# Two tiles instead of one merged and routed before the gathers, and the other three as one group under them, in a two-layer trunk kernel

## The chip, the core and the metric

The kernel runs on one core of a Trainium2 chip. The metric is the device time in microseconds (us) of one execution. Everything is float32 except two small mask operands.

## What is computed

Five tiles of 128 tokens (tile 0 is the context prompt, tiles 1 to 4 are the latent grid) of width 1024 go through two layers. Each layer has an attention-like sub-layer (three branches, merged by gates, then an output projection) and a product-key expert sub-layer. The reference, cut to what matters here:

```python
def layer(x, cond, lw, rope, ctx_cache):
    sh1, sc1, g1, sh2, sc2, g2 = jnp.split(jax.nn.silu(cond) @ lw['w_mod'] + lw['b_mod'], 6, axis=-1)
    h = rmsnorm(x, lw['g_attn_norm']) * (1 + sc1) + sh1
    mix, new_ctx = branches(h, lw, rope, ctx_cache)
    x = x + g1 * mix
    h = rmsnorm(x, lw['g_ffn_norm']) * (1 + sc2) + sh2
    x = x + g2 * peer(h, lw['w_pq'], lw['peer_keys'], lw['peer_u'], lw['peer_v'])

def one(hb):
    q = (hb @ w_pq).reshape(t, P_HEADS, 2, P_QDIM // 2)
    sc = jnp.einsum('thpd,hpkd->thpk', q, keys)
    sv, si = lax.top_k(sc, P_TOPK)
    cand = (sv[:, :, 0, :, None] + sv[:, :, 1, None, :]).reshape(t, P_HEADS, P_TOPK * P_TOPK)
    ...
    cv, ci = lax.top_k(cand, P_TOPK)
    ...
    gate = jax.nn.softmax(cv, axis=-1)
    act = jax.nn.gelu(jnp.einsum('thkd,td->thk', u_tab[eidx], hb))
    return jnp.einsum('thk,thkd->td', gate * act, v_tab[eidx])
```

`branches` computes the heads and the chunk branch, weights each projected branch by its gate and applies `w_out`; `one` is `peer` for a tile of 128 tokens. Each token takes 8 x 16 = 128 experts, each a row of 2 x 1024 numbers of a table in HBM.

## The kernel before

The program is a list of items, ITEMS, made by `schedule()`. Every engine walks the same list in order and does its own part of each item, and semaphores join them, so the list is the order on PE, DVE, ACT and SP alike. A layer has two stages.

**The front.** Norms and input projections of all tiles (`norm_and_inputs`), then `attention` of tile 0, then `merge` and `route` of tile 0 alone, then `attention` of tiles 1 to 4. A head of `attention` is: scores on PE (L888), their maximum on DVE (L1346), the exponential on ACT (L1069), transposes (L900) and the product with the values (L913) on PE. Where `attention` is given a list `among`, it deals the items of that list out evenly behind the heads.

**The slots.** A tile has 128 slots, one per chosen expert, so a layer has 640. Slot n is a gather of 128 rows of 8 KB (1 MB, POOL, L724) into one of the buffers `ring`, a dot product on DVE (item `E`, L1455), three small activations on ACT (`Ea`, L1116 to L1122), and four matmuls of 64 x 64 on PE (`Emm`, L985) that give the buffer free for the next gather. There are 11 buffers; six are there from the start, the others lie on memory that the merging still uses, and `RELEASE` says behind which item each comes in. `merge` and `route` of tiles 1 to 4 are cut into small pieces (`pieces`) and laid under the slots by `Line.spread(a, b, items)`, which spaces them from slot a to slot b by the rough costs of `cost`.

**Merging and routing a group.** `merge` (per group of tiles) runs over six column blocks: for every tile the gate logits (L751, 8 matmuls of 128 x 512) and the branch projection (L936, 4 matmuls); then the transposes `mT` (L942), the output projection `o` (L949, 16 matmuls per tile), the second norm `n2` (DVE) and the transposes `hT2` (L793). `route` runs over 16 query parts: `pq` (L961, 8 matmuls with 128 columns per tile of the group), `sc` (L969) and `tk1` on DVE, the top 16 of 128 keys per tile (L1183 to L1190). `choose` of a tile is 24 `tk2` items on DVE in four turns of six (L1417 to L1440), which turn the two top-16 lists into the expert numbers and gates, and two closing items.

**Weights.** 30 weight blocks of 1 MB (12 for the gates, 6 for the projections, 4 for the output, 8 for `pq`) are loaded by SP for each group, through a ring of three units; a unit is loaded again when its last matmul is done. With the groups below, a layer loads them three times:

```python
GROUPS = {0: (0,), 1: (1, 2), 2: (3, 4)}
```

**Modulation rows.** The rows scale, shift and gate of each sub-layer come out of `mod` items, go to HBM and come back broadcast to 128 partitions (`rows1`, `rows2`). The norm vector is loaded broadcast too (L653, L660), and DVE makes (1 + scale) * g of it (L1284, L1385).

Of the kernel before, what the change touches and what calls it, by code (L numbers as in the profile page):

```python
# [5 lines left out]
ALU = mybir.AluOpType  # L6
# [3 lines left out]
U32 = mybir.dt.uint32  # L10
# [169 lines left out]
GROUPS = {0: (0,), 1: (1, 2), 2: (3, 4)}  # L180
# [242 lines left out]
RELEASE = {6: lambda l: ("pq", l, 1, 15), 7: lambda l: ("pq", l, 2, 15), 8: lambda l: ("o", l, NT - 1, 1),  # L423
           9: lambda l: ("sc", l, 2, 15), 10: lambda l: ("n2", l, NT - 1)}
# [17 lines left out]
for _e, (_l, _t) in enumerate(ETILES):  # L442
    if _t >= 3:
        assert PLACE[("tk2", _l, _t, 0, 0)] > PLACE[("Emm", SLOTS * (_e - 1) - 1)]
    assert PLACE[("tkg", _l, _t)] < PLACE[("E", SLOTS * _e)]


def build(nc, ins, outs):
    with ExitStack() as ctx:
# [45 lines left out]
        grow1 = at(16384, D)  # L495
# [11 lines left out]
        modrow = lambda c, g: arena[32 * g:32 * g + 2, 256 * c:256 * (c + 1)]  # L507

# [10 lines left out]
        merged = lambda t: scr(0, D) if t == 0 else at(8192 + D * GROUPS[GROUP_OF[t]].index(t), D)  # L519
        sg = lambda j, t: scr(1024 + 512 * (j % 2), 512) if t == 0 else at(18432 + 512 * (j % 2), 512)  # L520
        pqb = lambda gid, q: scr(2048 + P * (q % 2), P) if gid == 0 else at(17408 + 256 * (q % 2), 256)
        scb = lambda gid, q: scr(2304 + P * (q % 2), P) if gid == 0 else at(17920 + 256 * (q % 2), 256)
        rows2 = [[at((13442, 12288)[c] + D * j, D) for j in range(3)] for c in range(2)]
        gnorm = [scr(3088, D), at(20480, D)]
        keys = [a.rearrange("p (q n) -> p q n", q=16) for a in (scr(4112, 2048), at(15360, 2048))]
# [3 lines left out]
        index = lambda t: (zt(0)[:, 1536:1664] if t == 0 else at(22016 + P * (t % 2), P)).bitcast(U32)  # L529
        gate = lambda t: zt(0)[:, 1664:1792] if t == 0 else at(22272 + P * (t % 2), P)  # L530
# [69 lines left out]
        def _(sp):  # L600
# [8 lines left out]
            for item in ITEMS:  # L609
# [18 lines left out]
                elif kind == "bmod":  # L628
                    if l:

                        for half in range(2):
                            sp.wait_ge(mod_stored[half], 64)
                        sp.wait_ge(*ready("tkg", l - 1, 1))
                        sp.wait_ge(dot_done, SLOTS)
                    for g in range(4):
                        src = row("b_mod", l).rearrange("a (n g j) -> a n g j", g=4, j=P)[:, :, g, :].partition_broadcast(2).rearrange("p a n j -> p (a n) j")
                        sp.dma_start(arena[32 * g:32 * g + 2, 0:1536].rearrange("p (n j) -> p n j", j=P), src).then_inc(bmod_in, 16)
                elif kind == "modst":
# [6 lines left out]
                elif kind == "rows1":  # L645
# [7 lines left out]
                    sp.dma_start(grow1, to_all(row("g_norm", l)[:, 0:D])).then_inc(rows1_in, 16)  # L653
                elif kind == "rows2":
                    c = item[2]
                    sp.wait_ge(mod_stored[1], 64 * (l + 1))
                    sp.wait_ge(*ready("om", l, (0, NT - 1)[c], 1))
                    for j, k in enumerate((2, 4, 3)):
                        sp.dma_start(rows2[c][j], to_all(modd[l][c:c + 1, k * D:(k + 1) * D])).then_inc(rows2_in, 16)
                    sp.dma_start(gnorm[c], to_all(row("g_norm", l)[:, D:2 * D])).then_inc(rows2_in, 16)  # L660
# [20 lines left out]
                elif kind == "keys":  # L681
# [887 lines left out]
```

## Time and profile before

| | |
|---|---|
| time, median of 3 runs | 5152.53 us (5148.38 to 5156.72) |
| span of the profiled execution | 5145.4 us |
| PE busy | 3978.3 us (77%) |
| DVE busy | 2905.9 us (56%) |
| ACT busy | 1635.7 us (32%) |
| data moved by DMA | 1640.19 MB, mean 319 GB/s |
| mean granted TensorE clock | 0.853 of full |

The profiled execution has no time of its own beside its span; the span runs from the first to the last instruction, and the three runs lie 3.0 to 11.3 us above it, the median 7.1 us.

The layers show as two like halves. Layer 0's first dot product of a slot starts at 729.8 us and its last at 2625.3 us; layer 1's first starts at 3298.6 us. In the front the DMA engines are mostly idle and PE is busy; in the slots the DMA engines are nearly full, and PE carries the merging too for the first 320 slots. A matmul of this source appears in the profile as two records.

### The profile page before, as it was taken

The page shows a single profiled execution, that of the slowest core. Times are in us where ns is not written, and L with a number is a line of the kernel's source. Part 1 is how long each engine was busy: PE and PEld are TensorE (multiplying, and loading weights), DVE is VectorE, ACT ScalarE, POOL GpSimd, SP SyncE. Part 2 cuts the span into 40 slices and gives each one's busy share as a digit, 9 for nine tenths or more (in the row PEclk, how much of TensorE's full clock was granted, in tenths as well). Part 3 has the DMA queues.
Part 4 walks back from the last instruction along what each step waited for, and adds up shares of the span by engine and source line. Part 5 has one row for each costly group of instructions (what it writes and reads, how often), then busy time and mean ns, then how long its engine had stood idle before and what let it go on. Part 6 is the DMA issues. An engine that isn't in the chain of part 4 may idle for free.

```text
span 5145.4 us, 62465 instructions
## 1 busy us (share of the span) xinstructions
PE 3978.3 (77%) x20366; PEld 1626.3 (32%) x20366; DVE 2905.9 (56%) x6315; ACT 1635.7 (32%) x4867; POOL 1556.1 (30%) x1453
## 2 busy tenths in 40 slices
PE   5988899778887666666679889997788887666666
PEld 3555653332223211111134556533322232111111
DVE  3543544675666676654445434446756667766544
ACT  0211542223333333333322115422233333333333
POOL 0210012233334444343312100132333344444432
PEclk8989999988999977666779899998889998677666
DMA  7126049899999999999941260498899999999998
GB/s 281 48 78 236 7 167 399 344 339 372 421 406 409 420 421 421 421 421 421 421 183 48 99 221 1 179 398 340 341 373 421 411 409 413 421 421 421 421 421 357
DMA packets 232449, 1640.19 MB, mean 319 GB/s; under 512 B 26688, under 2 KB 28864, under 8 KB 36800
## 3 DMA queue, kind: packets, MB, share of 16 engines
q0 software_dynamic: 184320, 1342.26, 63.8%
q1 hardware_dynamic: 47808, 293.94, 15.0%
q8 instruction: 166, 2.72, 0.2%
q14 instruction: 155, 1.27, 0.1%
HBM read 1632.82 MB, written 3.28 MB: 318 GB/s over the span
## 4 chain that ended last, share of the span: by engine, by line
PE 37%; DMA 35%; DVE 17%; issue 5%; ACT 4%; DVEq 2%; POOL 1%; SPq 0%; ACTq 0%; POOLq 0%
DMA arena<-in_experts,arena 30%; PE ps L751 12%; PE ps L985 8%; DVE sq L1455 6%; DMA front<-in_experts,arena 3%; PE ps L936 3%; PE ps L961 3%; DMA arena<-in_weights 2%; PE ps L888 2%; PE ps L949 2%; PE ps L913 2%; PE ps L900 1%; ACT arena L1122 1%; DVE arena L1185 1%; DVE negm L1346 1%
## 5 line engine op out<-in xcount | busy, mean ns | idle before, releaser
L985 PE MATMUL ps<-arena 64*64 64x512 f32 x9040 | 1569.3, 777 | 828.2 <-ACT arena L1122 813.5
L724 POOL DMA_INDIRECT arena<-in_experts,arena x1130 | 1261.1, 1116 | 2774.9 <-PE ps L985 1891.6
L1455 DVE CUSTOM_DVE_ANT_0 sq<-arena 128x1024 f32<-128x1024 f32 x1130 | 1386.1, 1227 | 909.4 <-DMA arena<-in_experts,arena 831.3
L985 PEld LDWEIGHTS ps<-arena 64*64 64x64 f32 x9040 | 312.8, 156 | 1923.1 <-issue 1900.5
L1116 ACT ACTIVATE arena<-arena 128x1 f32<-128x1 f32 x1280 | 258.4, 202 | 2073.9 <-DVE arena L1455 2058.2
L751 PE MATMUL ps<-arena 128*128 128x512 f32 (+3 forms) x1920 | 819.3, 574 | 21.9 <-DMA arena<-in_weights 20.0
L1122 ACT ACTIVATE arena<-ident,arena 128x128 f32<-128x128 f32 x1280 | 513.9, 402 | 91.8 <-issue 3.4
L751 PEld LDWEIGHTS ps<-arena 128*128 128x128 f32 x1920 | 360.3, 195 | 467.5 <-issue 427.0
L1118 ACT ACTIVATE arena<-arena 128x1 f32<-128x1 f32 x1280 | 376.7, 294 | 92.1 <-issue 5.2
L961 PE MATMUL ps<-arena 128*128 128x256 f32 (+1 forms) x1536 | 349.3, 372 | 6.3 <-issue 2.3
L961 PEld LDWEIGHTS ps<-arena 128*128 128x128 f32 x1536 | 251.7, 199 | 183.4 <-issue 150.5
L985 PE MATMUL ps<-front,arena 64*64 64x512 f32 x1200 | 210.6, 776 | 110.4 <-ACT arena L1122 106.3
L1455 DVE CUSTOM_DVE_ANT_0 sq<-front,arena 128x1024 f32<-128x1024 f32 x150 | 184.0, 1227 | 107.9 <-DMA front<-in_experts,arena 96.5
L724 POOL DMA_INDIRECT front<-in_experts,arena x150 | 156.7, 1045 | 282.1 <-PE ps L985 277.2
L936 PE MATMUL ps<-arena 128*128 128x512 f32 x480 | 230.1, 609 | 0.0
L1346 DVE TENSOR_REDUCE negm<-ps 128x1 f32<-128x768 f32 (+4 forms) x160 | 118.5, 744 | 188.7 <-PE ps L888 132.1
L888 PE MATMUL ps<-arena 96*128 96x512 f32 (+7 forms) x576 | 202.1, 464 | 4.7 <-ACT arena L1058 2.4
L706 POOL TENSOR_SCALAR ss<-ss 128x1 f32<-128x1 f32 (+2 forms) x84 | 32.2, 383 | 490.6 <-DVE ss L1268 263.1
L1069 ACT ACTIVATE arena<-ps,negm 128x768 f32<-128x768 f32 (+4 forms) x160 | 116.9, 731 | 196.6 <-DVE negm L1346 196.1
L949 PE MATMUL ps<-arena 128*128 128x512 f32 x320 | 160.4, 638 | 2.3 <-issue 2.3
L1183 DVE MAX8 arena<-arena 128x8 f32<-128x128 f32 (+1 forms) x240 | 81.3, 339 | 128.0 <-ACT arena L1099 113.3
L900 PE MATMUL ps<-ident,arena 128*128 128x128 f32 x704 | 112.9, 287 | 51.7 <-ACT arena L1069 50.2
(159 smaller groups left out, 3039.4 us busy)
## 6 DMA issues: line engine op xcount, KB each, us to landing
arena<-in_weights SPq DMA_DIRECT2D x242, 1024.0 KB
arena<-in_experts,arena POOLq DMA_INDIRECT x1130
arena<-mod_rows SPq DMA_DIRECT2D x24, 512.0 KB, 7.1
arena<-in_weights SPq DMA_DIRECT2D x8, 576.0 KB
arena<-in_keysT SPq DMA_DIRECT2D x4, 1024.0 KB, 12.9
arena<-in_g_norm SPq DMA_DIRECT2D x6, 512.0 KB, 9.4
arena<-in_weights SPq DMA_DIRECT2D x4, 768.0 KB
arena<-in_weights SPq DMA_DIRECT2D x6, 512.0 KB
```

The costliest lines, as they stand in the source:

```text
L724: pool.indirect_dma_start(out=ring[BUF[n]], out_offset=None, in_=ins["experts"], in_offset=bass.IndirectOffsetOnAxis(ap=index(t)[:, slot:s ...
L751: last = MM(dst[:, 0:cols], lhs[:, k, :], w[:, k % 4, :], start=k == 0, stop=k == DK - 1)
L888: last = MM(dst[:, c * P:(c + n) * P + sink], q, run[0:w, g, ks[c] * P:(ks[c] + n) * P + sink], start=True, stop=not masks)
L936: last = MM(dst, oT(t)[:, 4 * (bc // 2) + k, :], w[:, k, :], start=k == 0, stop=k == 3)
L949: last = MM(dst, merged(t)[:, k * P:(k + 1) * P], w[:, k % 4, :], start=k == 0, stop=k == DK - 1)
L961: last = MM(out, w[:, q % 2 * 8 + k, :], hT_of(ts)[:, :, k, :], start=k == 0, stop=k == DK - 1)
L985: last = MM(acc[h][to:to + 64, c * 512:(c + 1) * 512], diag[n % 4][lo:lo + 64, lo:lo + 64], ring[BUF[n]][lo:lo + 64, D + c * 512:D + (c + ...
L1116: A(gel[:, c:c + 1], dots[:, c:c + 1], ACT.Gelu_apprx_tanh)
L1118: A(wts[:, c:c + 1], gel[:, c:c + 1], ACT.Copy, scale=gate(n // SLOTS % NT)[:, s:s + 1])
L1122: A(diag[n % 4], ident[:], ACT.Copy, scale=wts[:, c:c + 1]).then_inc(diag_done, 1)
L1346: V.tensor_reduce(negm[:, c:c + 1], psum(item)[:, 0:n], AX.X, ALU.max, negate=True).then_inc(max_ready, 1)
L1455: V.tensor_tensor_reduce(out=sq[:], in0=ring[BUF[n]][:, 0:D], in1=h2_of_slot(n), scale=1.0, scalar=0.0, op0=ALU.mult, op1=ALU.add, accum_o ...
```

## The change

Tiles 0 and 1 form the group that is merged and routed in the front, behind the attention of both; tiles 2, 3 and 4 form one group under the slots. The choosing of tiles 0 and 1 is dealt out among the heads of tiles 2 to 4 (before: that of tile 0 among the heads of tiles 1 to 4), and tile 2 is chosen inside the routing of its group, in the place of tile 1. The memory plan, the releases of the buffers and the points at which rows and keys are loaded follow. The norm vector is folded into the scale rows before these go to HBM, on rows of two partitions, so its broadcast loads and the two wide DVE operations on it are gone.

```diff
-GROUPS = {0: (0,), 1: (1, 2), 2: (3, 4)}
+GROUPS = {0: (0, 1), 1: (2, 3, 4)}
...
-        s += attention(l, (0,)) + [("rows2", l, 0), ("keys", l, 0)]
-        s += merge(l, 0) + route(l, 0) + [("sink", l, 1)]
-        s += attention(l, (1, 2, 3, 4), choose(l, 0)) + [("rows2", l, 1), ("keys", l, 1), ("g2", l, 0)]
+        s += attention(l, (0, 1)) + [("rows2", l, 0)]
+        s += merge(l, 0) + [("keys", l, 0)] + route(l, 0) + [("sink", l, 1)]
+        s += attention(l, (2, 3, 4), choose(l, 0) + choose(l, 1)) + [("rows2", l, 1), ("keys", l, 1), ("g2", l, 0)]
         line = Line()
         line.slots(l)
-        line.spread(-3, 118, pieces(merge(l, 1) + route(l, 1, 1)))
-        line.spread(140, 236, choose(l, 2))
-        line.spread(118, 320, pieces(merge(l, 2) + route(l, 2)))
-        line.spread(322, 372, choose(l, 3))
+        line.spread(-3, 248, pieces(merge(l, 1) + route(l, 1, 2)))
+        line.spread(258, 340, choose(l, 3))
         if l == 0:
             line.spread(400, 630, mod_items(1))
-        line.spread(390, 490, choose(l, 4))
+        line.spread(350, 450, choose(l, 4))
...
-RELEASE = {6: lambda l: ("pq", l, 1, 15), 7: lambda l: ("pq", l, 2, 15), 8: lambda l: ("o", l, NT - 1, 1),
-           9: lambda l: ("sc", l, 2, 15), 10: lambda l: ("n2", l, NT - 1)}
+RELEASE = {6: lambda l: ("pq", l, 1, 15), 7: lambda l: ("pq", l, 1, 15), 8: lambda l: ("o", l, NT - 1, 1),
+           9: lambda l: ("sc", l, 1, 15), 10: lambda l: ("n2", l, NT - 1)}
...
                     for g in range(4):
                         src = row("b_mod", l)...
                         sp.dma_start(arena[32 * g:32 * g + 2, 0:1536]..., src).then_inc(bmod_in, 16)
+                        src = row("g_norm", l)...
+                        sp.dma_start(arena[32 * g:32 * g + 2, 1536:2048]..., src).then_inc(bmod_in, 16)
...
-                sp.dma_start(grow1, to_all(row("g_norm", l)[:, 0:D])).then_inc(rows1_in, 16)
...
+                    if item[2] == 0:
+                        sp.wait_ge(*full("o", l, 1, 1))
                     sp.dma_start(keys[item[2]], ...)
...
+                    elif c in (1, 4):
+                        dve.drain()
+                        for g in range(4):
+                            row = modrow(c, g)[:, b % 2 * P:(b % 2 + 1) * P]
+                            last = STT(row, row, 1.0, normrow(c, g)[...], ALU.add, ALU.mult)
...
-                        for c in range(2):
-                            STT(scale1[c], scale1[c], 1.0, grow1, ALU.add, ALU.mult)
-                        dve.drain()
```

How the instructions move, at three places. First DVE among the heads of layer 0, before: L1346 is the maximum of a head, L1431 to L1440 are pieces of a choosing.

```order
L1346 TENSOR_REDUCE negm<-ps 128x1 x2
L1431 TENSOR_TENSOR arena<-arena,iota 128x512
L1433 TENSOR_TENSOR arena<-arena 128x512
L1435 TENSOR_REDUCE arena<-arena 128x32
L1346 TENSOR_REDUCE negm<-ps 128x1 x3
L1431 TENSOR_TENSOR arena<-arena,iota 128x512
L1433 TENSOR_TENSOR arena<-arena 128x512
L1435 TENSOR_REDUCE arena<-arena 128x32
L1438 SCALAR_TENSOR_TENSOR arena<-arena 128x32
```

And now, among the heads of tile 2 (L1180 to L1187 and L1418 to L1426 are the pieces; the line numbers of the changed kernel are a few lower):

```order
L1346 TENSOR_REDUCE negm<-ps 128x1
L1180 MAX arena<-arena 128x8
L1182 MAX_INDEX arena<-arena 128x8
L1183 MATCH_REPLACE sq<-arena 128x256
L1185 MAX arena<-sq 128x8
L1187 MAX_INDEX arena<-arena,sq 128x8
L1346 TENSOR_REDUCE negm<-ps 128x1
L1418 TENSOR_TENSOR arena<-arena 128x32
L1419 TENSOR_SCALAR arena<-arena 128x32
L1420 TENSOR_SCALAR arena<-arena 128x32
L1422 CAST arena<-arena 128x64
L1346 TENSOR_REDUCE negm<-ps 128x1
```

Two or three maxima in a row stood between two pieces; now a piece stands behind every maximum, 52 items over 48 heads instead of 26 over 64.

Second, PE at the first slots, where L985 is the four matmuls of a slot, L751 and L936 the gates and projections of the merging, before:

```order
L751 MATMUL ps<-arena 128x512 x8
L936 MATMUL ps<-arena 128x512 x4
L985 MATMUL ps<-arena 64x512 x4
L751 MATMUL ps<-arena 128x512 x4
L985 MATMUL ps<-arena 64x512 x4
L751 MATMUL ps<-arena 128x512 x2
L985 MATMUL ps<-arena 64x512 x4
L751 MATMUL ps<-arena 128x512 x2
L985 MATMUL ps<-arena 64x512 x4
```

And now, the same with L982, L748 and L933:

```order
L748 MATMUL ps<-arena 128x512 x8
L982 MATMUL ps<-arena 64x512 x4
L933 MATMUL ps<-arena 128x512 x2
L982 MATMUL ps<-arena 64x512 x4
L933 MATMUL ps<-arena 128x512 x2
L982 MATMUL ps<-arena 64x512 x4
L748 MATMUL ps<-arena 128x512 x2
L982 MATMUL ps<-arena 64x512 x4
L748 MATMUL ps<-arena 128x512 x2
```

Two matmuls of the merging stand between two slots nearly everywhere, where two and four alternated. In the list of items the merging under the slots ended at slot 60 for tiles 1 and 2 (their routing at 116) and at 240 for tiles 3 and 4 (318); now that of tiles 2 to 4 ends at slot 136 and their routing at 246. There were six buffers up to slot 116, seven up to 242, nine up to 320 and then eleven; now there are six up to slot 139, eight up to 242 and then eleven.

Third, PE in the front from the transposes of the merged rows to the first query parts, before:

```order
L942 MATMUL ps<-ident,arena 128x128 x8
L949 MATMUL ps<-arena 128x512 x16
L793 MATMUL ps<-ident,arena 128x128 x8
L961 MATMUL ps<-arena 128x128 x16
L969 MATMUL ps<-arena 128x128
L961 MATMUL ps<-arena 128x128 x8
```

And now:

```order
L939 MATMUL ps<-ident,arena 128x128 x16
L946 MATMUL ps<-arena 128x512 x32
L790 MATMUL ps<-ident,arena 128x128 x16
L958 MATMUL ps<-arena 128x256 x16
L966 MATMUL ps<-arena 128x128 x2
L958 MATMUL ps<-arena 128x256 x8
L966 MATMUL ps<-arena 128x128 x2
```

The output projection has 32 matmuls instead of 16, a query part keeps its 8 matmuls but with 256 columns instead of 128. Ahead of these rows the gates and projections of a column block stand twice, once for each tile. SP issues 60 weight blocks fewer over the program, 200 instead of 260.

## Rows read from the trace of the kernel before

**Rows 1.** the page's first line

```profile
span 5145.4 us, 62465 instructions
```

**Rows 2.** busy time of each engine by stretch, in us, then clock, DMA share, GB/s

```profile
core 0: us, PE busy (x) PEld busy (x) DVE busy (x) ACT busy (x) POOL busy (x), PEclk, DMA share, GB/s
...
473.10:513.00 39.90, 37.60 (x289) 34.80 (x290) 22.18 (x113) 7.78 (x31) 0.00 (x0) 0.96 0.54 185
...
566.00:720.00 154.00, 142.09 (x1120) 100.55 (x1119) 82.41 (x167) 84.72 (x162) 1.10 (x1) 1.00 0.01 3
729.80:962.00 232.20, 220.42 (x840) 74.10 (x840) 104.56 (x174) 63.02 (x200) 64.75 (x61) 0.98 0.98 396
962.00:1165.00 203.00, 146.03 (x768) 73.04 (x768) 157.01 (x480) 58.23 (x198) 62.19 (x56) 0.84 0.89 334
1165.00:1587.00 422.00, 355.00 (x1564) 112.28 (x1564) 262.66 (x520) 142.23 (x446) 159.87 (x142) 0.93 0.98 399
```

**Rows 3.** the same view for the gather's dot product L1455, two records per slot

```profile
729.80:962.00 232.20, 76.53 (x124) 0.98 0.98 396
962.00:1165.00 203.00, 68.00 (x110) 0.84 0.89 334
1165.00:1587.00 422.00, 172.04 (x279) 0.93 0.98 399
1587.00:1766.00 179.00, 78.72 (x129) 0.98 1.01 421
...
4410.00:4733.00 323.00, 158.03 (x256) 0.71 1.01 421
```

**Rows 4.** groups of PE by line, 729 to 962 us

```profile
L985 PE MATMUL ps<-arena 64*64 64x512 f32 x408 | 56.0, 622 | 6.9 <-ACT arena L1122 6.9
```

**Rows 5.** timeline of PE in the slots: start, length

```profile
871.07 1.09 PE L985 MATMUL ps<-arena 64*64 64x512 f32 x8
872.09 1.98 PE L936 MATMUL ps<-arena 128*128 128x512 f32 x4
```

**Rows 6.** the chain that ended last, front of layer 0: start, length

```profile
378.43 10.80 DMA arena<-in_weights
...
402.28 6.87 PE ps L751 x16
409.14 3.43 PE ps L936 x8
...
447.43 13.98 PE ps L949 x32
...
478.72 2.06 PE ps L961 x16
481.14 2.06 PE ps L961 x16
```

**Rows 7.** timeline of PE after the last output projection of tile 0

```profile
470.05 1.94 PE L793 MATMUL ps<-ident,arena 128*128 128x128 f32 x8 [8.65 <-DVE arena L1401]
```

**Rows 8.** timeline of DVE under the slots of layer 1

```profile
3621.38 0.29 DVE L1183 MAX8 arena<-arena 128x8 f32<-128x128 f32 x1
...
3623.32 1.23 DVE L1455 CUSTOM_DVE_ANT_0 sq<-arena 128x1024 f32<-128x1024 f32 x1 [0.16 <-issue]
...
3624.69 1.23 DVE L1455 CUSTOM_DVE_ANT_0 sq<-arena 128x1024 f32<-128x1024 f32 x1
...
3632.48 0.69 DVE L1417 TENSOR_TENSOR arena<-arena 128x512 f32<-128x512 f32 x1
...
3648.65 1.23 DVE L1455 CUSTOM_DVE_ANT_0 sq<-arena 128x1024 f32<-128x1024 f32 x1 [0.16 <-issue]
```

**Rows 9.** groups by line over the heads of tiles 2 to 4

```profile
L1346 DVE TENSOR_REDUCE negm<-ps 128x1 f32<-128x768 f32 (+2 forms) x48 | 41.7, 869 | 51.2 <-PE ps L888 44.0 <-PE ps L893 5.8
```

**Rows 10.** timeline of DVE at layer 1's start

```profile
2642.35 2.36 DVE L1284 SCALAR_TENSOR_TENSOR arena<-arena 128x1024 f32<-128x1024 f32 x2
```

**Rows 11.** timeline of SP at the start

```profile
9.63 3.60 SPq L637 DMA_DIRECT2D arena<-in_b_mod  x4
```

More of the change, by code:

```diff
@@ L517, in build @@
         oT = lambda t: zt(t)[:, 0:1536].rearrange("p (k n) -> p k n", k=12)
[L519 to L525, printed above, removed]
+        merged = lambda t: scr(D * t, D) if t < 2 else ar(HT0 + D, D) if t == 4 else at(8192 + D * (t - 2), D)
+        sg = lambda j, t: scr(2048 + 512 * (j % 2), 512) if t < 2 else at(18432 + 512 * (j % 2), 512)
+        pqb = lambda gid, q: scr(2048 + 256 * (q % 2), 256) if gid == 0 else at(17408 + 384 * (q % 2), 384)
+        scb = lambda gid, q: scr(2560 + 256 * (q % 2), 256) if gid == 0 else at(18176 + 384 * (q % 2), 384)
+        rows2 = [[a(D * j, D) for j in range(3)] for a in (lambda i, n: at(13442 + i, n), lambda i, n: scr(3072 + i, n), lambda i, n: at(12288 + i, n))]
+        keys = [a.rearrange("p (q n) -> p q n", q=16) for a in (scr(0, 2048), at(15360, 2048))]
         g2 = at(19456, D)
@@ L528, in build @@
         diag = [at(21504 + P * r, P) for r in range(4)]
-        index = lambda t: (zt(0)[:, 1536:1664] if t == 0 else at(22016 + P * (t % 2), P)).bitcast(U32)
-        gate = lambda t: zt(0)[:, 1664:1792] if t == 0 else at(22272 + P * (t % 2), P)
+        index = lambda t: zt(t)[:, 1536:1664].bitcast(U32)
+        gate = lambda t: zt(t)[:, 1664:1792]
         h2 = lambda t: zt(t)[:, 0:D]
@@ L656, in _ @@
                     sp.wait_ge(mod_stored[1], 64 * (l + 1))
[L657 to L660, printed above, removed]
+                    sp.wait_ge(*ready("om", l, (1, NT - 1)[c], 1))
+                    for copy, who in ((2, 1),) if c else ((0, 0), (1, 1)):
+                        for j, k in enumerate((2, 4, 3)):
+                            sp.dma_start(rows2[copy][j], to_all(modd[l][who:who + 1, k * D:(k + 1) * D])).then_inc(rows2_in, 16)
                 elif kind == "g2":
@@ L876, in _ @@
                             pe.wait_ge(*ready("sink", l, 0))
-                        elif (t, m) == (1, 1):
+                        elif (t, m) == (2, 1):
                             pe.wait_ge(*ready("sink", l, 1))
@@ L1220, in _ @@
                     if b == 0:
-                        dve.wait_ge(bmod_in, 64 * (l + 1))
+                        dve.wait_ge(bmod_in, 128 * (l + 1))
                     dve.wait_ge(*full(*item))
@@ L1231, in _ @@
                             last = TS(row, row, 0.5, None, ALU.mult)
+                    elif c in (1, 4):
+                        dve.drain()
+                        for g in range(4):
+                            row = modrow(c, g)[:, b % 2 * P:(b % 2 + 1) * P]
+                            last = STT(row, row, 1.0, normrow(c, g)[:, b % 2 * P:(b % 2 + 1) * P], ALU.add, ALU.mult)
                     done(last)
@@ L1382, in _ @@
                     t, c = item[2:]
-                    if t < 2 and c == 0:
-                        dve.wait_ge(rows2_in, 64 * (2 * l + t + 1))
-                        STT(rows2[t][1], rows2[t][1], 1.0, gnorm[t], ALU.add, ALU.mult)
-                        dve.drain()
+                    if t in (0, 2) and c == 0:
+                        dve.wait_ge(rows2_in, 144 * l + (144 if t else 96))
                     dve.wait_ge(*full(*item))
-                    done(TT(sq[:, 0:512], psum(item), rows2[min(t, 1)][0][:, c * 512:(c + 1) * 512], ALU.mult))
+                    done(TT(sq[:, 0:512], psum(item), rows2[min(t, 2)][0][:, c * 512:(c + 1) * 512], ALU.mult))
                     dve.drain()
@@ L1410, in _ @@
                     t, u, j = item[2:]
-                    e0 = l * NT + t
                     fi = i16f.rearrange("p (h e k) -> p h e k", h=2, e=2)
                     if j == 0:
-                        if u == 0 and t >= 3:
-                            dve.wait_ge(slot_used, SLOTS * (e0 - 1))
                         v4 = top_v(t)[:, u * 64:(u + 1) * 64].rearrange("p (h e k) -> p h e k", h=2, e=2)
```

15 lines of the change are left out of this document (7 added, 8 removed).

## The prediction

> **What bounds the kernel now.** I read the span first, then busy time by stretch, then in each stretch what an engine waits for. The span is 5145.4 us [rows 1]. In the front PE is the bound: 142.1 of 154 us over the heads of tiles 2 to 4, 37.6 of 39.9 us in the routing of tile 0, while the DMA engines do next to nothing over the heads [rows 2]. Under the slots the bound moves. From 729.8 to 962 us, where tiles 1 and 2 are merged, 62 slots take 232.2 us, 3.75 each [rows 3]. PE is busy for 220.4 us [rows 2], its largest slot group waited 6.9 us there [rows 4], and matmuls of a slot and of the merging follow each other without a gap [rows 5]; the DMA engines are at 0.98 too [rows 2]. From 962 to 1165 us (routing and choosing) 55 slots take 3.69 us each [rows 3], with PE at 146 of 203 us, DVE at 157 and DMA at 0.89 [rows 2]: DVE, whose order is fixed, comes nearest. From 1165 to 1587 us DMA is the bound, 3.03 us a slot; to 1766 us it is 2.78, and with no other work 323 us for 128 slots, 2.52 each, at 421 GB/s [rows 3].
>
> So the change takes 30 MB of weights and one tile's PE work per layer out of a stage where PE and DMA are both full, and puts the PE work into a front where PE is full and DMA idle. The question is whether the slots give back what the front loses.
>
> **The front, per layer.** Gates and projections of tile 1: six column blocks of 6.87 + 3.43 us [rows 6], 61.8 us. Its loads hide: the ring's reload has the same lead as before, behind the last tile's gates. The first reload was late before (10.8 us of DMA in the chain [rows 6], part of it beside slow matmuls); now 10.3 us more of PE work stand ahead of it, and I take 6 us back: +55.8. Output projection of tile 1: +14.0 [rows 6]. Transposes of two tiles overlap one copy: -1. The norm `n2` of tile 1 queues on DVE behind that of tile 0, whose part was idle time of 8.65 us on PE [rows 7]: about 13 instead, +4.5. Query parts: one took 2.42 us (478.72 to 481.14 [rows 6]); with twice the columns it lies between 2.42 and 4.84. DVE sets a floor, two top-16 steps of 1.9 us each (3621.38 to 3623.32 less the short wait [rows 8]). I take 4.2: 16 x 1.8 = +28.5, and 1.9 at the end, when the next heads wait for DVE's last step.
>
> The heads of tiles 2 to 4 now have 52 items of choosing instead of some 20 of 26. A turn of six takes 12.1 us (3632.48 to 3648.65 less three slots of 1.37, which is 3623.32 to 3624.69 [rows 8]), so eight turns are 97 us, against some 37 before: +60 us on DVE. DVE was busy for 82.4 of 154 us [rows 2], and 51.2 us idle stood ahead of its maxima [rows 9]; it comes to 142 of 154. If all fits it costs nothing, if nothing fits 60. I take 11, near the low end, because the idle time is longer than the addition; what is late is the maximum behind a piece of 2.5 us, and with it the exponential and the transposes that PE waits for.
>
> Front: 55.8 + 14 - 1 + 4.5 + 28.5 + 1.9 + 11 = +115 us per layer.
>
> **The slots, per layer.** Slots 0 to 320 took 1036.2 us for 321 (642 records [rows 3]), so 1033. Now:
> - Slots 0 to 137, merging of three tiles. PE: 137 slots x 1.02 (871.07 to 872.09) and 132 pieces of two matmuls x 1.9 [rows 5], some 7 for transposes: 398 us. DMA: 137 + 22 transfers of 1.05 MB, 396 us at 421 GB/s and 418 at 399 [rows 2, 3]. Two full engines with six buffers between them: 415. Ends: 398 and 445.
> - Slots 137 to 248, routing and choosing. DVE: 48 top-16 steps x 1.9, four turns x 12.1, 111 slots x 1.37 = 292 us. The same sum for 962 to 1165 us gives 185 where 203 were taken, a factor of 1.10 [rows 3, 8]: 321. DMA alone would give 119 x 1.05 / 421 GB/s = 296.
> - 72 slots x 2.52 = 182 [rows 3].
>
> 918 against 1033: -115 us per layer. The last 320 slots stay as they are.
>
> **Norm vectors, rows and keys.** Layer 1 starts without the two wide steps: -2.4 us [rows 10]. Layer 0 loses the same and one load, but four more small DMAs stand on SP ahead of the fourth weight block (four took 3.60 us [rows 11]), and one block has a small step more: between -2 and +3, taken as -0.6. The rows for the front's second sub-layer are 3 MB as before. The keys wait for the last output projection, and PE's pause and the transposes cover them. Folding the norm into the slots' rows saves DVE a step there that PE's work hid.
>
> **Sum.** 5145.4 + 2 x 115 - 2 x 115 - 3 = 5142.4 us of span. The median of the runs lies 7.1 us above the span: **5149.5 us**, 3 below the median before. A measurement of this kernel can tell about 0.2%, 10 us, from no change. The error of the two large terms, some 5 us in the front and 10 in the slots per layer, makes 5119 to 5180.
>
> **A rule against the reading of PE.** In the merging slots PE's matmuls are busy for 220.4 of 232.2 us and its weight loads for 74.1 [rows 2]. The Trainium skill (Perfetto Trace Analysis, Identifying the Most-Contended Engine) says that matmul busy time is no measure of how full TensorE is, and that the weight loads' share is; by that, 32%, PE would have room here. The trace disagrees as I read it: hardly a wait [rows 4], and no gaps [rows 5].
>
> **Rivals.**
> - *DMA alone sets the slots* (27%): the merging is spread thinner, so PE stops blocking, and the buffers' slack evens out DVE's turns. For: 2.52 to 2.78 us where little else runs. Against: PE still needs 398 us for 137 slots. Then 396 + 296 + 182 = 874, 44 less per layer: 5061 us.
> - *DVE bounds the heads* (16%): pieces behind every maximum delay the next one, and PE, in order, waits for the exponential. It decides once DVE's work per head passes PE's 154 / 48 = 3.2 us; DVE comes to 142 / 48 = 3.0, without gaps. Two thirds of the 60 us would show, 29 more than I take per layer: 5208 us. The routing stage would suffer alike.
> - *PE was not the bound in the merging slots* (7%): then taking its work out is worth nothing there, and the slots gain only the time of 30 weight blocks, 30 x 1.05 / 421 GB/s = 75 us per layer: 5230 us. It is what the rule above would make of it.
> - *The loads don't fall as meant* (7%): the keys' wait on SP stands ahead of five weight blocks, and PE waits for them in the routing of the front, some 12 us per layer: 5174 us.
>
> The forecast keeps 43%.
>
> **Numbers.** Faster by over 0.2% (below 5142): the first rival and three eighths of the forecast's range, 0.43. Within: 0.15. Slower: 0.42, the other three rivals and the rest. The range 5062 to 5225 us leaves out the last rival but one, the upper part of the second and what falls below the first.
>
> **What would show it.** Merging in the front 70 us longer, a query part of 4.2 us there, heads of tiles 2 to 4 in about 157 us with DVE over 90% busy; slots at 3.03 us up to 137, 2.9 up to 248, 2.52 behind; 63 MB less moved. The forecast is wrong if PE stands waiting for maxima by more than 20 us over the heads, or if the merging slots run above 3.25 or the routing slots above 3.1 us.

## The result: 1.6% slower, outside the range

The changed kernel takes **5230.88 us** (median of 4 runs, 5227.78 to 5233.57) against 5153.48 us for the kernel before in the same comparison (4 runs, 5148.38 to 5156.72): a ratio of 1.0158, with a 95% interval of 1.0143 to 1.0172. The prediction was 5149.5 us, with a range up to 5225. One run of the experiments below, of the kernel before with its top-16 steps later, took 10751.7 us at a granted clock of 0.323 and is left out of that experiment's time.

The page of the changed kernel, first the span and the busy times:

```profile
span 5230.0 us, 61246 instructions
...
PE 4028.6 (77%) x19854; PEld 1583.7 (30%) x19854; DVE 2900.1 (55%) x6339; ACT 1630.1 (31%) x4799; POOL 1516.4 (29%) x1453
...
DMA packets 223883, 1577.22 MB, mean 302 GB/s; under 512 B 25744, under 2 KB 27984, under 8 KB 35920
...
PE 44%; DMA 31%; DVE 15%; issue 4%; ACT 3%; DVEq 2%; SPq 0%; POOL 0%; ACTq 0%; POOLq 0%
```

The span grew by 84.6 us [rows 1]. The 63 MB of weights are gone (1640.19 to 1577.22 MB), and the time went up all the same. Where it went shows when both traces are cut at the same events: the starts of a layer's first dot product of a slot, of that of slot 320, and of the last.

| | before | after | difference | forecast |
|---|---|---|---|---|
| layer 0, start to slot 0 | 729.8 | 857.5 | +127.7 | +115 |
| layer 0, slots 0 to 320 | 1036.1 | 951.5 | -84.6 | -115 |
| layer 0, slots 320 to 639 | 859.3 | 856.9 | -2.4 | 0 |
| layer 1, last dot product of layer 0 to slot 0 | 673.3 | 795.9 | +122.6 | +115 |
| layer 1, slots 0 to 320 | 1034.2 | 953.9 | -80.3 | -115 |
| layer 1, slots 320 to 639 | 801.1 | 802.9 | +1.8 | 0 |

The forecast left 30 to 35 us per layer too much with the slots and 8 to 13 too little with the front. The table of windows over layer 0 says in which stretch: busy time of each engine in us, then granted clock, DMA share and GB/s. The five windows of the front are the last heads of tiles 0 and 1, gates and projections, output projection with the norm, the query parts up to the first maximum of tile 2, and the heads of tiles 2 to 4 from that maximum to their last. The last three are slots 0 to 137, 137 to 248 and 248 to 320.

```profile
core 0: us, PE busy (x) PEld busy (x) DVE busy (x) ACT busy (x) POOL busy (x), PEclk, DMA share, GB/s
371.70:418.20 46.50, 43.77 (x354) 33.10 (x354) 16.09 (x24) 26.44 (x53) 0.00 (x0) 0.99 0.00 1
418.20:541.80 123.60, 123.60 (x291) 54.67 (x290) 13.11 (x19) 7.79 (x13) 0.00 (x0) 1.00 0.49 168
541.80:585.80 44.00, 32.42 (x97) 15.97 (x94) 18.51 (x42) 4.10 (x4) 0.00 (x0) 0.91 0.42 149
585.80:663.60 77.80, 72.88 (x336) 61.07 (x336) 50.86 (x257) 13.31 (x33) 0.00 (x0) 0.96 0.32 109
663.60:835.40 171.80, 143.06 (x1040) 102.05 (x1040) 122.01 (x298) 81.19 (x153) 0.00 (x0) 0.92 0.00 1
857.50:1273.00 415.50, 395.47 (x1636) 120.86 (x1636) 213.18 (x354) 134.57 (x433) 149.11 (x136) 0.98 0.99 404
1273.00:1640.00 367.00, 259.25 (x1264) 90.84 (x1264) 260.50 (x745) 117.31 (x373) 123.64 (x117) 0.86 0.93 362
1640.00:1809.00 169.00, 107.61 (x580) 23.78 (x580) 123.56 (x240) 66.06 (x219) 80.50 (x72) 0.74 1.00 414
```

**The front.** Cut in the same way, before had 70.8 us for gates and projections, 29.6 for the output projection and the norm, 44.3 for the query parts, 145.4 for the heads of tiles 2 to 4 and 18.5 from there to slot 0. Now they are 123.6, 44.0, 77.8, 171.8 and 22.1 (857.5 less 835.4): +52.8, +14.4, +33.5, **+26.4** and +3.6. What lies ahead got 3 us shorter. The first three lie within some 3 us of their terms (55.8, 17.5 and 30.4); the 3.6 us behind the heads had no term. Some 2 us of these are the first eight gate matmuls of the merging, 9.14 us at a granted clock of 0.77 instead of 7.03 at 1.00. The heads' window of before, for its row:

```profile
565.90:711.30 145.40, 134.79 (x1068) 95.89 (x1066) 79.82 (x161) 81.31 (x154) 0.00 (x0) 1.00 0.00 1
```

DVE is busy for 42 us more there, PE's idle time goes from 10.6 to 28.7 us, and its granted clock from 1.00 to 0.92, with nearly the same matmuls busy for 8.3 us more. In layer 1 the same stretch went from 145.4 to 174.6 us.

**The merging slots.** 415.5 us for slots 0 to 137, where the forecast had 415. PE is busy for 395 of them and the DMA engines at 0.99 and 404 GB/s; both remained full [rows 2].

**The routing slots.** 367.0 us for slots 137 to 248, where the forecast had 321. Here none of the engines is full: PE 71%, DVE 71%, DMA 0.93 at 362 GB/s. When nobody is full somebody waits, so the waits of this window come next (who <- for whom: us in total, times, longest):

```profile
POOL arena L721 <- PE ps L982: 186.0, 89, 5.3
PEld ps L982 <- issue: 181.8, 97, 5.3
ACT arena L1113 <- DVE arena L1450: 178.3, 85, 8.8
PE ps L982 <- ACT arena L1119: 99.8, 62, 4.5
DVE arena L1180 <- ACT arena L1096: 59.8, 15, 6.3
```

Read from below it is a circle. DVE, at the top-16 step (L1180), stands 59.8 us, 15 times some 4 us, for ACT's copy of the scores (L1096). PE stands 99.8 us for the small activations of the slots (L1119), these 178.3 us for DVE's dot products (L1450), and POOL, with 186.0 us, for the matmuls that give a buffer free. In 962 to 1165 us of before, the waits that answer to these were:

```profile
ACT arena L1116 <- DVE arena L1455: 125.2, 37, 6.8
POOL arena L724 <- PE ps L985: 111.3, 42, 10.8
...
PE ps L985 <- ACT arena L1122: 50.4, 35, 4.5
...
DVE arena L1183 <- ACT arena L1099: 22.1, 15, 8.9
```

One query part of the changed kernel shows it in order of time (start, length, engine, line; the idle time before it and what ended that in brackets). First PE:

```profile
1302.55 1.56 PE L958 MATMUL ps<-arena 128*128 128x384 f32 x4
1304.04 1.09 PE L982 MATMUL ps<-front,arena 64*64 64x512 f32 x8
1305.06 0.94 PE L966 MATMUL ps<-arena 128*128 128x128 f32 x6
1305.92 1.09 PE L982 MATMUL ps<-arena 64*64 64x512 f32 x8
1307.59 1.09 PE L982 MATMUL ps<-arena 64*64 64x512 f32 x8 [0.58 <-ACT arena L1119]
1308.61 1.56 PE L958 MATMUL ps<-arena 128*128 128x384 f32 x4
1312.85 0.66 PE L982 MATMUL ps<-arena 64*64 64x512 f32 x4 [2.68 <-ACT arena L1119]
```

ACT and DVE over the same time:

```profile
1304.15 0.49 ACT L1090 ACTIVATE arena<-ps 128x384 f32<-128x384 f32 x1 [5.54 <-PE ps L958]
...
1306.03 0.49 ACT L1096 ACTIVATE arena<-ps 128x384 f32<-128x384 f32 x1 [0.47 <-PE ps L966]
```

```profile
1299.30 1.22 DVE L1450 CUSTOM_DVE_ANT_0 sq<-arena 128x1024 f32<-128x1024 f32 x1 [1.25 <-DMA arena<-in_experts,arena]
...
1306.56 0.29 DVE L1180 MAX8 arena<-arena 128x8 f32<-128x128 f32 x1 [6.03 <-ACT arena L1096]
...
1308.46 0.30 DVE L1180 MAX8 arena<-arena 128x8 f32<-128x128 f32 x1
...
1310.40 1.23 DVE L1450 CUSTOM_DVE_ANT_0 sq<-arena 128x1024 f32<-128x1024 f32 x1 [0.16 <-issue]
```

DVE has run ahead: its last dot product is over at 1300.5 us. The next thing on its list is the top 16 of this query part, whose scores PE makes only at 1305.06, because a query part's last piece, a slot and the copy L1090 come first. So DVE stands 6.03 us. Then it has two top-16 steps of 1.9 us to do before its next dot product at 1310.40, a slot whose matmuls PE reaches at about 1310.2 (1308.61 + 1.56) and starts at 1312.85, 2.68 us late. First DVE stood for PE's work, then PE for DVE's.

The list puts `tk1` (DVE) directly behind the `sc` (PE, ACT) that it reads. Engines that walk one list each at its own pace come together at such a place. My theory was therefore: **the stand at `tk1` costs the 46 us**. Rivals: DVE's work in itself, three steps without a dot product between them (5.7 us; in this timeline it is two), or something in the weight loads.

### The profile page after: what moved, and what is told of

It reads as the page before. It is cut to its first block, busy times and chain, and to the rows that moved or that the text cites. A ratio compares the mean times of both kernels' runs of the same rounds, so it can differ in the third digit from the quotient of the medians.

```text
span 5230.0 us, 61246 instructions
## 1 busy us (share of the span) xinstructions
PE 4028.6 (77%) x19854; PEld 1583.7 (30%) x19854; DVE 2900.1 (55%) x6339; ACT 1630.1 (31%) x4799; POOL 1516.4 (29%) x1453
## 2 busy tenths in 40 slices
DMA packets 223883, 1577.22 MB, mean 302 GB/s; under 512 B 25744, under 2 KB 27984, under 8 KB 35920
## 4 chain that ended last, share of the span: by engine, by line
PE 44%; DMA 31%; DVE 15%; issue 4%; ACT 3%; DVEq 2%; SPq 0%; POOL 0%; ACTq 0%; POOLq 0%
DMA arena<-in_experts,arena 26%; PE ps L748 14%; PE ps L982 10%; DVE sq L1450 5%; PE ps L958 5%; PE ps L933 4%; DMA front<-in_experts,arena 3%; PE ps L946 2%; PE ps L885 2%; PE ps L910 1%; DVE negm L1346 1%; DVE arena L1182 1%; DMA arena<-in_weights 1%; PE ps L897 1%; DVE arena L1185 1%
## 5 line engine op out<-in xcount | busy, mean ns | idle before, releaser
L982 PE MATMUL ps<-arena 64*64 64x512 f32 x9088 | 1658.0, 812 | 881.0 <-ACT arena L1119 846.2
L721 POOL DMA_INDIRECT arena<-in_experts,arena x1136 | 1216.9, 1071 | 2958.0 <-PE ps L982 1828.0
L1450 DVE CUSTOM_DVE_ANT_0 sq<-arena 128x1024 f32<-128x1024 f32 x1136 | 1392.6, 1226 | 980.3 <-DMA arena<-in_experts,arena 916.5
L982 PEld LDWEIGHTS ps<-arena 64*64 64x64 f32 x9088 | 322.3, 162 | 2105.0 <-issue 2078.1
L1113 ACT ACTIVATE arena<-arena 128x1 f32<-128x1 f32 x1280 | 258.2, 202 | 1919.9 <-DVE arena L1450 1919.6
L748 PE MATMUL ps<-arena 128*128 128x512 f32 (+3 forms) x1920 | 791.5, 560 | 1.9 <-ACT arena L1027 0.9
L1119 ACT ACTIVATE arena<-ident,arena 128x128 f32<-128x128 f32 x1280 | 513.9, 402 | 91.5 <-issue 3.0
L748 PEld LDWEIGHTS ps<-arena 128*128 128x128 f32 x1920 | 353.7, 191 | 419.2 <-issue 380.7
L982 PE MATMUL ps<-front,arena 64*64 64x512 f32 x1152 | 196.1, 750 | 95.2 <-ACT arena L1119 95.0
L958 PEld LDWEIGHTS ps<-arena 128*128 128x128 f32 x1024 | 195.0, 202 | 174.8 <-issue 121.9
L1450 DVE CUSTOM_DVE_ANT_0 sq<-front,arena 128x1024 f32<-128x1024 f32 x144 | 176.6, 1226 | 122.2 <-DMA front<-in_experts,arena 112.4
L933 PE MATMUL ps<-arena 128*128 128x512 f32 x480 | 231.1, 612 | 0.0
L1346 DVE TENSOR_REDUCE negm<-ps 128x1 f32<-128x768 f32 (+4 forms) x160 | 118.7, 744 | 152.9 <-PE ps L885 102.9
L1180 DVE MAX8 arena<-arena 128x8 f32<-128x128 f32 (+1 forms) x240 | 81.1, 338 | 178.1 <-ACT arena L1096 162.2
```

Of the source, the lines that this page charges most:

```text
L721: pool.indirect_dma_start(out=ring[BUF[n]], out_offset=None, in_=ins["experts"], in_offset=bass.IndirectOffsetOnAxis(ap=index(t)[:, slot:s ...
L748: last = MM(dst[:, 0:cols], lhs[:, k, :], w[:, k % 4, :], start=k == 0, stop=k == DK - 1)
L933: last = MM(dst, oT(t)[:, 4 * (bc // 2) + k, :], w[:, k, :], start=k == 0, stop=k == 3)
L958: last = MM(out, w[:, q % 2 * 8 + k, :], hT_of(ts)[:, :, k, :], start=k == 0, stop=k == DK - 1)
L982: last = MM(acc[h][to:to + 64, c * 512:(c + 1) * 512], diag[n % 4][lo:lo + 64, lo:lo + 64], ring[BUF[n]][lo:lo + 64, D + c * 512:D + (c + ...
L1113: A(gel[:, c:c + 1], dots[:, c:c + 1], ACT.Gelu_apprx_tanh)
```

## The experiments

All numbers are beside the kernel before on the same chip.

### The top-16 steps one query part later (e1)

```diff
+def route_later(l, gid, early=None):
+    s = []
+    last = len(GROUPS[gid])
+    for q in range(18):
+        tops = [("tk1", l, gid, q - 2, j) for j in range(last)] if q >= 2 else []
+        for j in range(4):
+            if q < 16:
+                i = ("pq", l, gid, q)
+                s += [("part", i, j, 4)] if j < 3 else [i]
+            s += tops[j:j + 1]
+        s += [("sc", l, gid, q - 1)] if 1 <= q <= 16 else []
+        if q > 1 and (q - 1) % 4 == 0 and early is not None:
+            s += turn(l, early, (q - 1) // 4 - 1)
...
-        line.spread(-3, 248, pieces(merge(l, 1) + route(l, 1, 2)))
+        line.spread(-3, 248, pieces(merge(l, 1)) + route_later(l, 1, 2))
```

> The changed kernel; only the order of the routing under the slots differs: each top-16 step of DVE stands one query part later in the list (behind sc of the next part's predecessor, not directly behind its own sc), one step behind each quarter of a query part. Theory A (DVE, in order, stands for the score copy of its own part, 59.8 us in the stretch 1262 to 1640 us, and PE then stands for the slots' activations behind it, 99.8 us): most of DVE's stand goes, 25 to 40 us per layer, so 5150 to 5180 us. Theory B (DVE's work itself, 292 us for 111 slots, with short stands as in the kernel before, is the price): no change beyond 10 us, 5220 to 5240 us.

Measured: 5137.77 us (10 runs, 5128.9 to 5143.56) beside 5144.04 (15 runs), a ratio of **0.9985** (0.9976 to 0.9995). Against the change's 1.0158 this is 1.7% or some 90 us, more than the 50 to 80 that I expected. The windows of slots 0 to 137 and 137 to 248:

```profile
855.60:1270.70 415.10, 397.59 (x1636) 121.97 (x1636) 213.06 (x353) 134.44 (x433) 151.68 (x136) 0.97 0.99 404
1270.70:1591.90 321.20, 249.51 (x1264) 87.78 (x1264) 260.39 (x745) 116.53 (x373) 131.63 (x117) 0.88 1.01 413
```

The routing slots take 321.2 us instead of 367.0 with the same work (DVE busy for 260.4 and 260.5 us), and the DMA engines are full. The waits in them, with L1197 for the top-16 step and L1113 for the copy of the scores:

```profile
PE ps L999 <- ACT arena L1136: 63.9, 45, 4.5
```

```profile
L1467 DVE CUSTOM_DVE_ANT_0 sq<-arena 128x1024 f32<-128x1024 f32 x99 | 121.4, 1226 | 28.3 <-DMA arena<-in_experts,arena 15.4 <-issue 9.1
L1197 DVE MAX8 arena<-arena 128x8 f32<-128x128 f32 (+1 forms) x56 | 17.6, 314 | 9.3 <-ACT arena L1113 4.4
```

The second fence is the groups of DVE by line (busy us, mean ns, idle time before and its releasers). DVE's stand for the scores fell from 59.8 to 4.4 us, and PE's for the slots' activations from 99.8 to 63.9. What DVE waits for most is now the DMA. Slots 0 to 320 took 905.8 and 907.7 us in the two layers; the front and the heads (171.5 us) did not move. The theory held: neither the work of DVE as such nor the weight loads, which are the same here, are the cause of the 46 us.

### The same delay, but in a row (e8)

```diff
     for q in range(18):
-        tops = [("tk1", l, gid, q - 2, j) for j in range(last)] if q >= 2 else []
         for j in range(4):
             if q < 16:
                 i = ("pq", l, gid, q)
                 s += [("part", i, j, 4)] if j < 3 else [i]
-            s += tops[j:j + 1]
+        s += [("tk1", l, gid, q - 2, j) for j in range(last)] if q >= 2 else []
         s += [("sc", l, gid, q - 1)] if 1 <= q <= 16 else []
```

This is against the edit above, which does two things: it delays the steps and takes them apart.

> The changed kernel; the three top-16 steps of a query part stand one part later as in the first experiment, but in a row, not one behind each quarter. If DVE's stand for its own part's score copy was the loss, most of the gain of the first experiment stays: 5140 to 5160 us. If three steps in a row, 5.6 us, holding up the slots' dot products was the loss, it goes: 5200 us and more.

Measured: 5140.6 us (10 runs) beside 5146.77 (21 runs), a ratio of 0.9989 (0.998 to 0.9998), the same as with the steps apart. The routing slots took 322.9 us. Their waits, for PE:

```profile
PE ps L998 <- ACT arena L1135: 67.7, 47, 5.4
```

DVE's stand for the scores is down to 0.3 us. So the delay did all of it, and the row of three cost nothing that shows.

### The same in the kernel before (e4)

```diff
-        line.spread(-3, 118, pieces(merge(l, 1) + route(l, 1, 1)))
+        line.spread(-3, 118, pieces(merge(l, 1)) + route_later(l, 1, 1))
...
-        line.spread(118, 320, pieces(merge(l, 2) + route(l, 2)))
+        line.spread(118, 320, pieces(merge(l, 2)) + route_later(l, 2))
```

> The kernel before with its top-16 steps one query part later in both groups under the slots, nothing else. Theory A: DVE stood 22.1 us for score copies from 962 to 1165 us, some of which shows; 10 to 20 us less per layer, 5115 to 5135 us. Theory B (such stands are hidden as long as PE or DMA are the bound there): 5145 to 5160 us.

Measured: 5126.94 us (5 runs) beside 5144.04, a ratio of 0.9968 (0.9955 to 0.9982), some 17 us in all, as expected. Slots 0 to 320 took 1028.2 and 1020.5 us, 8 and 14 less, and most of it lies in slots 64 to 137 (256 to 245 us). The fault was in the kernel before too, but it cost 8 to 14 us a layer there, near the low end of the 10 to 20 that I expected, and 46 in the change. That is why a factor read from the kernel before could not give its size.

### Tile 1 chosen under the slots (e2)

```diff
-        s += attention(l, (2, 3, 4), choose(l, 0) + choose(l, 1)) + ...
+        s += attention(l, (2, 3, 4), choose(l, 0)) + ...
...
+        line.spread(4, 110, choose(l, 1))
```

> The changed kernel; the choosing of tile 1 stands under slots 4 to 110 instead of among the heads of tiles 2 to 4. Theory A (DVE is the bound of these heads: they take 172 us against 146 before, and DVE has room in the merging slots, 209 of 404 us busy): the heads go back to about 150 us and the slots pay under 8, so 15 to 20 us less per layer, 5190 to 5200 us. Theory B (the work is only moved, the slots pay its 48 us in full): 5240 to 5290 us.

Measured: 5193.29 us (4 runs), a ratio of 1.0093 (1.0076 to 1.011), as expected. The heads of tiles 2 to 4:

```profile
665.90:816.20 150.30, 136.65 (x1060) 97.62 (x1060) 86.02 (x183) 81.17 (x153) 0.00 (x0) 0.97 0.00 1
```

150.3 us instead of 171.8, with 36 us less on DVE, and PE's clock back to 0.97. ACT's wait for the maxima, and PE's for the exponential, in 690 to 830 us, which holds 126 us of the heads:

```profile
ACT arena L1067 <- DVE negm L1347: 58.5, 36, 4.0
...
PE ps L898 <- ACT arena L1067: 8.7, 12, 2.6
```

and in the changed kernel itself, in 690 to 850 us, which holds 145 us of them:

```profile
ACT arena L1066 <- DVE negm L1346: 75.9, 37, 4.3
...
PE ps L897 <- ACT arena L1066: 19.6, 15, 2.8
```

The two windows differ in length; over the whole heads ACT waits 71.8 us here and 92.7 in the change, and PE 12.6 and 24.1.

Slots 0 to 320 took 957.3 and 954.5 us, 6 and 1 more. The choosing of tile 1 costs some 22 us among the heads and 1 to 6 under the merging slots, where DVE is half idle (213 of 415.5 us busy).

### Both (e3)

```diff
-        s += attention(l, (2, 3, 4), choose(l, 0) + choose(l, 1)) + ...
+        s += attention(l, (2, 3, 4), choose(l, 0)) + ...
...
-        line.spread(-3, 248, pieces(merge(l, 1) + route(l, 1, 2)))
+        line.spread(-3, 248, pieces(merge(l, 1)) + route_later(l, 1, 2))
+        line.spread(4, 110, choose(l, 1))
```

> The changed kernel with both edits: top-16 steps one query part later under the slots, and tile 1 chosen under slots 4 to 110. If the two losses are separate, as theory A has it, their gains add: 5115 to 5145 us, faster than both kernels. If one hides the other, no better than the better of the two alone.

Measured: **5100.65 us** (4 runs, 5097.21 to 5102.82), a ratio of 0.9914 (0.9898 to 0.9931). It beats both kernels. Its windows of slots 0 to 137 and 137 to 248:

```profile
834.60:1253.40 418.80, 394.12 (x1636) 120.64 (x1636) 256.00 (x477) 137.62 (x436) 153.03 (x136) 0.98 0.99 401
1253.40:1574.60 321.20, 249.59 (x1264) 88.28 (x1264) 260.50 (x746) 116.70 (x373) 140.09 (x117) 0.88 1.01 414
```

The two repairs add up: the ratios alone took 0.0173 and 0.0065 off 1.0158, which gives 0.9920. They are also what makes the regrouping worth having: with the later order in both, the kernel before runs at 0.9968 and the regrouped one at 0.9985, so the two are hardly apart; only with tile 1 chosen under the slots does it pass, at 0.9914. Whether the kernel before would gain too if its own choosing among the heads moved under the slots was not run.

### Half of the gates' and the output projection's matmuls, after (e6) and before (e7)

Which engine was behind in the merging slots was one of the prediction's questions, and a rival and the Trainium skill's rule hung on it. The edit is the same in both kernels: it leaves out four of the eight contraction steps of the gates and of the output projection, for the tiles merged under the slots. The branch projections and all weight loads stay.

```diff
-            def project(dst, lhs, blocks, cols, steps):
+            def project(dst, lhs, blocks, cols, steps, some=False):
                 for k in steps:
+                    if some and k in (1, 2, 5, 6):
+                        continue
...
-                    done(project(dst, hT(t), blocks, 512, steps(DK)))
+                    done(project(dst, hT(t), blocks, 512, steps(DK), GROUP_OF[t] > 0))
...
                     for k in steps(DK):
+                        if GROUP_OF[t] and k in (1, 2, 5, 6):
+                            continue
```

> The changed kernel with 4 of the 8 contraction steps of the gates and of the output projection left out for the tiles merged under the slots; the weight loads stay. PE's work over slots 0 to 137 falls by some 90 us, from 398 to 306 us. If PE set the pace of these slots (415 us now, 3.03 a slot), they fall to the DMA limit of about 396 to 400 us; if DMA did, they keep 410 to 416 us. The routing slots 137 to 248 stay at 367 us either way.

> The kernel before with the same steps left out. If PE was the bound while tiles 1 and 2 were merged (slots 0 to 62, 3.75 us each), the slots fall towards the DMA limit of (62 + 22) x 1.05 MB / 421 GB/s = 209 us, so 64 slots take 215 to 225 us instead of 240. If PE was not the bound there (the prediction's third rival), they stay at 238 to 241 us.

Measured, one run of each: 5219.24 us after and 5098.48 before. The first 64 slots of layer 0, in the changed kernel with fewer matmuls:

```profile
859.80:1044.00 184.20, 160.62 (x678) 42.67 (x682) 90.03 (x145) 63.41 (x203) 68.56 (x63) 0.94 1.01 421
```

In the kernel before, with fewer matmuls, the same 64 slots:

```profile
726.00:953.20 227.20, 179.64 (x732) 54.56 (x736) 111.20 (x190) 65.06 (x204) 67.81 (x61) 0.94 1.00 410
```

And in the kernel before as it is:

```profile
729.80:969.70 239.90, 223.11 (x852) 75.97 (x856) 111.15 (x189) 64.32 (x204) 64.75 (x61) 0.97 0.96 389
```

In the changed kernel these 64 slots go from 188.4 to 184.2 us and stop at 421 GB/s. Slots 0 to 137 take 410.1 us instead of 415.4, with PE busy for 338 us instead of 395: the DMA engines set their pace, and the PE work left out was worth only 5 us. (I had expected PE to come down to 306; its granted clock was 0.93 there instead of 0.98.) In the kernel before the 64 slots go from 239.9 to 227.2 and stop at 410 GB/s, where I had expected 215 to 225 if PE were the bound, and 238 or more if it were not. Both engines were nearly full: 43 us less of PE's busy time gave 13 us, and then the DMA engines set the pace. In the change the routing slots took 369 us with fewer matmuls in the merging, against 367 without the edit, so the stand at `tk1` is no after-effect of the merging.

### The norm vectors folded alone (e5)

```diff
-                        for c in range(2):
-                            STT(scale1[c], scale1[c], 1.0, grow1, ALU.add, ALU.mult)
-                        dve.drain()
...
+                    elif c in (1, 4):
+                        dve.drain()
+                        for g in range(4):
+                            row = modrow(c, g)[:, b % 2 * P:(b % 2 + 1) * P]
+                            last = STT(row, row, 1.0, normrow(c, g)[...], ALU.add, ALU.mult)
```

This is the kernel before with this part of the change and its loads alone.

> The kernel before with the norm vectors folded into the scale rows as in the change, and nothing else of it. As in the prediction's sum: 1 to 4 us less in all, 5140 to 5144 us where the kernel before stands at 5144; rival, the four more small DMAs ahead of the fourth weight block delay the start: 2 to 6 us more.

Measured: 5139.49 us (11 runs) beside 5146.77 (21 runs), a ratio of 0.9988 (0.9979 to 0.9997): a gain of some 6 us, with an interval of 1.5 to 11. Layer 0's first dot product came at 730.6 us instead of 729.8, so that nothing of it shows there. In the one trace of each, the front of layer 1 (from the last dot product of layer 0 to the first of layer 1) took 664.3 us instead of 673.3; 4 of these 9 us are there at its first transposes, which start 18.2 instead of 22.3 us behind that last dot product, where the two wide steps of 2.4 us stood. Where the rest lies is open.

## Why the prediction was wrong, point by point

**Wrong: the term for slots 137 to 248.** This is the step that failed. The prediction took a factor of 1.10 on DVE's 292 us for what gets lost between the engines, 321 us in all. Measured were 367, a factor of 1.26. The sum of the work was not at fault, as the same work ran in 321 us in e1; the factor was. It stood for a wait, and it was carried over as if it belonged to the work. Much of that wait had a place: 22.1 us of DVE at L1183 for the scores in that window. The table of waits of before, read for that window, would have shown it, and the question to ask was what the stand becomes when a query part has 384 columns instead of 256 on PE and seven slots instead of three or four ahead of its scores, and when three top-16 steps instead of two hold up DVE behind it. It became 59.8 us.

The delayed order (e1, e8) takes the stand away and gives 321 to 323 us. That this is the forecast's number is partly chance: the DMA engines were at 413 GB/s there. They move the blocks and slots counted in the forecast, and fill the five buffers that come in there as well (two at slot 139, three at 242): 362 GB/s x 367 us is 133 MB, or 127 transfers of 1.05 MB, where the forecast had 119; the five buffers are most of the rest. At 421 GB/s that is 316 us. These buffers are the reason, as I read it, for 72 slots in 169.0 us behind it (2.35 each) instead of the forecast's 182: 414 GB/s x 169.0 us is only 67 transfers. So the term for these 72 slots was 13 us too long. The base was 3 us too short: 1036.1 us are 320 slots, from the start of slot 0 to the start of slot 320, and the prediction, whose window took in the dot product of slot 320, read them as 321. 46 less 13 less 3 is the 30 us by which layer 0's slots fell short.

That the stand grew just because the query part got longer is argued from the timeline; no run changed the length of a query part alone.

**Wrong in size: the term for the heads.** 11 us were taken, "near the low end" of 0 to 60, "because the idle time is longer than the addition". As it stands that is a misreading: the 51.2 us before the maxima [rows 9] are shorter than the 60 added; only DVE's idle time as a whole, 72 of 154 us, is longer. The addition was too large as well. The 12.1 us of a turn are elapsed time, pauses between its instructions included, and DVE's busy time rose by 42 us, to 122.0 of 171.8 (71%) instead of 142 of 154. The heads took 26.4 us more all the same. After the change 30.6 us of the idle time before the maxima still stood there:

```profile
L1346 DVE TENSOR_REDUCE negm<-ps 128x1 f32<-128x768 f32 (+2 forms) x47 | 40.9, 873 | 30.6 <-PE ps L885 25.8 <-PE ps L890 1.3
```

DVE had room, but not when it was wanted: a piece begins when it is its turn, and the maximum behind it comes late, with the exponential and PE's transposes. PE's idle time went up by 18.1 us, and its matmuls took 8.3 us more at the lower granted clock; together 26.4. The second part was in no term of the forecast. The rival "DVE bounds the heads" had priced 40 us in all and described the delay rightly, but the condition it set, more than 3.2 us of DVE's work per head, was not met (122.0 / 48 = 2.5); its remark that the routing stage would suffer alike named the larger of the two losses, but gave it neither a place nor a price.

**Right: the other terms of the front.** Gates and projections +52.8 for 55.8; output projection with transposes and norm +14.4 for 17.5; query parts and the wait of the next heads +33.5 for 30.4. Missing was a term for the 3.6 us behind the heads. A query part takes 4.2 us in the chain, as taken:

```profile
510.91 6.87 PE ps L748 x16
517.77 3.43 PE ps L933 x8
...
544.95 20.62 PE ps L946 x48
...
600.26 3.72 PE ps L958 x16
604.45 3.72 PE ps L958 x16
```

**Right: the merging slots.** 415.5 us against 415. The choice of a value between PE's 398 and the DMA engines' 396 to 418 us held, and e6 shows that it was the DMA engines' that decided, all but some 5 us.

**Right: the loads and the last 320 slots.** 63 MB less, and 2.4 us less and 1.8 more. The rival "the loads don't fall as meant" has nothing to show: gates and projections came in under their term. One reading in that part was off: the rows for the front's second sub-layer are 3 MB now, two copies of three rows of 512 KB, but were 2 MB before, one copy and the norm vector. It cost nothing that shows.

**The rival "DMA alone sets the slots"** had 874 us for slots 0 to 320. Even with the stand gone they take 905 to 908.

**The rival "PE was not the bound in the merging slots"** falls with e7, though not by much: taking matmuls away gave 12.7 of 239.9 us, with the same loads. Its 5230 us is the measured time by luck. It had the slots 75 us shorter for the loads alone; measured were 84.6, made up of a merging stretch that gained 80.6 us (496.0 to 415.4 for slots 0 to 137), routing slots that lost 31 (335.8 to 367.1) and 72 slots that gained 35 (204.3 to 169.0), and the front cost 127.7 instead of 115.

The Trainium skill (Perfetto Trace Analysis, Identifying the Most-Contended Engine) judges TensorE's headroom by the weight loads' busy share and by MFU (the share of the peak FLOPs), not by the matmuls' busy time. The trace and e7 disagree for the first of these: the weight loads' share was 32% (76.0 of 239.9 us) and PE set the pace all the same. MFU stands in no view here. The page was right in one respect: only 13 us lay between PE and the next bound, and the matmuls' busy share of 93% did not tell that.

**Right in sign, small: the norm fold.** -3 us taken, 1.5 to 11 less measured.

**The signs that the prediction set.** It called itself wrong if the routing slots ran above 3.1 us or if PE stood for the maxima by more than 20 us over the heads. Both came: 3.31 us a slot, and 24.1 us of PE for the exponential behind the maxima.

In sum, for layer 0: the routing slots cost 46 us more than forecast and the heads 15; the slots behind the routing gave 13 back, the base 3, and the rest of the front 2 together (6 under its terms and 3 ahead of them, less the 3.1 of the query parts and the 3.6 behind the heads). That is 43 us (30.4 and 12.7), and 42 in layer 1 (34.7 and 7.6). With the 3 us of the norm, which had been taken off, it is the 88 us between the forecast's span of 5142.4 and the 5230.0 of the profile.

## What to carry to other kernels

Where several in-order engines walk one list, an item directly behind the one that feeds it can make its engine stand for the whole of the feeding engine's backlog, and that engine then stands for it in turn: try one stage between the two, and look for waits that stand at one line, before a loss factor read from the old kernel is carried over to a stage with longer pieces. Idle time that stands ahead of an instruction on the critical chain need not be room for other work: here 30.6 of 51.2 us were still there when the heads ended 26 us late. Fill the engine where nobody waits for it soon, as tile 1's choosing was filled into the merging slots for 1 to 6 us instead of 22.

## What the runs showed of the hardware

- Taking waits away left DVE's busy time as it was and raised the traffic: 111 slots with 260 us of DVE work ran in 367 us at 362 GB/s and in 321 us at 413 GB/s. Gathers and weight loads together reached the 421 GB/s that gathers reach alone [rows 3] (184.2 us at 421 GB/s with both).
- PE's mean granted clock was lower where it waited more. Over the heads it was 1.00, the higher of its two levels throughout, when PE was busy for 134.8 of 145.4 us, 0.92 for 143.1 of 171.8, and 0.97 for 136.7 of 150.3. So 18 us more of waiting came with 8 us more of the same matmuls, about one and a half times the wait in all.
- A matmul of 128 rows took 0.86 us with 512 columns (6.87 us for eight) and 0.47 us with 256 (3.72 us for eight), so that the two tiles' query parts cost 1.7 times one tile's (4.2 against 2.42 us) and routing two tiles together saved PE little: what it saves is loads.
